# Swapping the halves for the rotary embedding by a matmul instead of by DMAs, and writing the saved residual rows in one run

## The chip, the core and the metric

The kernel runs on one core of a Trainium2 chip. The core has five engines with instruction streams of their own: TensorE (PE in the profile; its weight loads are PEld), VectorE (DVE), ScalarE (ACT), GpSimd (POOL) and SyncE (SP), which here issues nearly all DMAs. They meet only through semaphores. The metric is the device time of one execution in microseconds (us).

## The reference, cut to what matters

Two layers work on 1024 latent tokens and 256 context tokens of width 1024. Each layer has a mixing part and a feed-forward part (SwiGLU). The mixing part projects its input (`u @ w_in`) into heads of four kinds and closes with `@ w_out`. One kind is differential attention, whose queries and keys are turned by a rotary embedding:

```python
def _apply_rope(x, cos, sin):
    x1, x2 = jnp.split(x, 2, axis=-1)
    return jnp.concatenate([x1 * cos - x2 * sin, x1 * sin + x2 * cos], axis=-1)

    qA = _apply_rope(_heads_qk(qA_l), *rope_a)
    kA_all = jnp.concatenate([kA_ctx, _apply_rope(_heads_qk(kA_l), *rope_a)], axis=3)
    ...
    h_lat = h_lat + gm * _rms_norm(y_lat, g_post_mix[l])
    f_lat = _swiglu(_modulate(_rms_norm(h_lat, g_pre_ffn[l]), sf, cf), ...)
    h_lat = h_lat + gf * _rms_norm(f_lat, g_post_ffn[l])
```

Heads of differential attention are 32 wide. On the chip a feature is a partition, so x1 and x2 of a head are two neighbouring blocks of 16 partitions, and the embedding needs each row of 128 partitions once as it is and once with neighbouring blocks of 16 exchanged.

## The kernel before, in words

Activations lie feature-major in SBUF: `R[128, 32 rows, 1280 tokens]`. The rows are named by their bases H (residual), U, G and Y. A product of 128 output features with all tokens is a "unit": `gemm_unit` (line 696) takes one unit's weights (128 x 1024, split into two float16 parts `whi` and `wlo`) and issues, for each block of 512 tokens and each of the 8 input blocks, three matmuls. Weights come by `stage` (two buffers) from SP; ACT makes `whi` (`hi_part`), DVE makes `wlo` (`lo_part`, line 1680), and PE waits for `w_lo`. SP waits for `w_lo` of two units before it reuses a stage buffer. The order of instructions on each engine is written out by hand, and all engines run the same list of units.

**The attention units.** Units 16 to 21 of each layer's `w_in` (the A units, `A_UNITS`) are the queries, keys and values of differential attention: units 16 to 19 are the four rows to be rotated (`arow(0)` to `arow(3)`), units 20 and 21 the values. Layer 0 works on 1280 tokens everywhere, in chunks of 512, 512 and 256; in layer 1, rows 2 and 3 (units 18 and 19) cover 1024 tokens, in two chunks of 512. `rotary(l)` lists the chunks: 12 in layer 0 and 10 in layer 1. SP fetches the tables before them (lines 600 to 603): the two tables of cosine and sine (`ropeA`, 640 KB each) into X and `stk` into SW, all after `yb_done`, the last result of the retention part that runs ahead. Only DVE waits for these tables before the A units (line 2206); PE waits for them behind all six (line 1127).

The exchanged copy of a row is made by eight DMAs of 16 partitions each, SBUF to SBUF, from `arow(i)` into row G + i (line 614), as soon as ACT has moved the unit out of PSUM (`slot_free`). DVE multiplies this copy with the sine table into T (line 2214), multiplies the row with the cosine table in place (line 2215) and adds the two (line 2218, semaphore `rot`); ACT writes the high half (`rot_hi`) and DVE the low half (`rot_lo`).

A second rotary embedding, that of the retention heads, stands earlier in each layer (lines 986 to 992). It is done otherwise: after each unit PE multiplies two chunks by a permutation matrix `perm` in float32 into PSUM banks 6 and 7, and DVE reads the exchanged chunk there (lines 2049 to 2051).

**Saving the residual.** The first feed-forward pass (`gu`, part 0, first half of the tokens) has 16 units (0 to 15 here). While it runs, the residual rows H of the second half are finished (`GATE_SLOTS["rows"]`: rows 0 and 1 in slot 2, row 2 in slot 3, rows 3 and 4 in slot 4, rows 5, 6 and 7 in slots 5, 6 and 7; DVE line 1842, semaphore `h_rows`), and SP writes the eight rows of 640 KB to `h_save` in HBM, one behind each of the weight fetches of units 8 to 15 (lines 637 to 644). ACT waits for `h_saved` only before the next pass. In slot i DVE does first `lo_part` of unit i + 1, then the norm's steps of slot i, then the evacuation of unit i. In slot 9 the norm's step is the diagonal for the second normalization (lines 1783 and 1788, with a step of POOL between them), and PE spreads it (line 750) between unit 9 and unit 10.

Of the kernel before, what the change touches and what calls it, by code (L numbers as in the profile page):

```python
# [18 lines left out]
ALU = mybir.AluOpType  # L19
# [5 lines left out]
P = 128  # L25
D = 1024
KD = D // P
LAYERS = 2
CTX, LAT = 256, 1024
TOK = CTX + LAT  # L30
# [89 lines left out]
def build(nc, a, out):  # L120
    with ExitStack() as ctx:
# [71 lines left out]
        def xrow(i):  # L193
# [55 lines left out]
            a_tab=48, swapped=16 * 4 * (P // 16), rot=12, rot_hi=12, rot_lo=12, stk_ps=48, stk_act=24, stk_dve=24,  # L249
# [111 lines left out]
        SAVED = ((0,), (1,), (2,), (3,), (4,), (5,), (6,), (7,))  # L361
# [167 lines left out]
        def _(sp):  # L529
# [45 lines left out]
            for l in range(LAYERS):  # L575
# [28 lines left out]
                for i in range(4):  # L604
                    sp.wait_ge(S["w_lo"], unit0(l, "in") + ahead + i - 1)
                    sp.dma_start(stage[:, i % 2, :, :], a["w_in"][l][ahead + i]).then_inc(w_landed[i % 2], 16)

                    sp.wait_ge(S["slot_free"], unit0(l, "in") + 17 + i)
                    c0 = 0 if i < 2 else first_tok(l)
                    for b in range(P // 16):  # L610
                        if i and b == 0:

                            sp.wait_ge(S["swapped"], at("swapped", l) + 16 * i * (P // 16))
                        sp.dma_start(R[16 * b:16 * b + 16, G + i, c0:TOK], arow(i)[16 * (b ^ 1):16 * (b ^ 1) + 16, c0:TOK]
                                     ).then_inc(S["swapped"], 16)
# [18 lines left out]
                for q, nf in enumerate(FPARTS):  # L634
                    gu, down = a["w_gu"][l][2 * f0:2 * (f0 + nf)], a[f"w_down{q}"][l]
                    if q == 0:
                        ahead = 2 * nf - len(SAVED)
                        stream(unit0(l, "gu", q), ahead, KD, gu[0:ahead])
                        for x, rows in enumerate(SAVED):
                            stream_one(unit0(l, "gu", q) + ahead + x, KD, gu[ahead + x])  # L640
                            for d in rows:

                                sp.wait_ge(S["h_rows"], rows_before(4 * l + 1, 1) + d + 1)
                                sp.dma_start(h_save[d], R[:, H + d, :]).then_inc(S["h_saved"], 16)
# [48 lines left out]
        def _(pe):  # L693
# [280 lines left out]
            for l in range(LAYERS):  # L974
# [147 lines left out]

                pe.wait_ge(S["yb_sum"], at("yb_sum", l) + NTILE - tq)
                for u in range(A_UNITS):
                    gemm_unit(u0 + 16 + u, u % 2, KD, U, 0 if u < 2 or u >= 4 else t0)

                pe.wait_ge(S["a_tab"], at("a_tab", l) + 48)
# [544 lines left out]
        def _(dve):  # L1672
# [318 lines left out]
            for l in range(LAYERS):  # L1991
# [214 lines left out]
                dve.wait_ge(S["a_tab"], at("a_tab", l) + 48)  # L2206
                for v in range(A_UNITS):
                    lo_part(u0 + 16 + v + 1, (v + 1) % 2, KD)
                    for m, (i, c0, c1) in enumerate(rotary(l)):
                        if i != v - 1:  # L2210
                            continue
                        w, row = c1 - c0, arow(i)
                        dve.wait_ge(S["swapped"], at("swapped", l) + 16 * (i + 1) * (P // 16))
                        TT(T[:, 0:w], R[:, G + i, c0:c1], xrow(3)[:, c0:c1], ALU.mult)
                        own.link(TT(row[:, c0:c1], row[:, c0:c1], xrow(2)[:, c0:c1], ALU.mult))
                        if m:
                            dve.wait_ge(S["rot_lo"], at("rot_lo", l) + m)
                        TT(T[:, 512:512 + w], row[:, c0:c1], T[:, 0:w], ALU.add).then_inc(S["rot"], 1)
                        dve.wait_ge(S["rot_hi"], at("rot_hi", l) + m + 1)
                        TT(arow16(i, c0 + c1, 2 * c1), T[:, 512:512 + w], arow16(i, 2 * c0, c0 + c1),  # L2220
                           ALU.subtract).then_inc(S["rot_lo"], 1)
# [360 lines left out]
```

## Time and profile before

| what | value |
|---|---|
| median of 3 runs | 3365.28 us (3364.32 to 3373.95) |
| the profiled execution's own time | 3365.28 us |
| PE busy | 2931.6 us, 87% of the span |
| DVE busy | 2009.5 us, 60% |
| ACT busy | 1198.9 us, 36% |
| chain that ended last | PE 55%, issue 23%, DVE 15%, ACT 5% |
| mean granted clock of PE | 0.924 of full speed |

The span is the time from the first to the last instruction of the profiled execution. The chain is followed back from the last instruction to what released it. In a timeline, "x2" merges instructions that follow each other, and the brackets give the idle time of the engine ahead of the instruction and what ended it. A float32 matmul stands as two records in the profile.

### The profile page before, as it was taken

What the parts mean: (1) busy time and instruction counts of PE and PEld (TensorE: products, weight loads), DVE (VectorE), ACT (ScalarE), POOL (GpSimd) and SP (SyncE); (2) the same over time, 40 slices, a digit from 0 to 9 for tenths busy, and PEclk for the clock granted to TensorE, in tenths of its full rate; (3) what the DMA queues carried; (4) which work ended last, traced back from release to release, by engine and by line L of the source; (5) the groups of instructions that cost most, each with busy time, mean ns of one, the idle gap of its engine ahead of it and who ended that gap; (6) DMA issues with size and microseconds to landing.
All of it is one profiled execution on the core that took longest, in us unless ns stands there. A gap on an engine that the chain in (4) does not pass through costs nothing.

```text
span 3362.7 us, 46590 instructions
## 1 busy us (share of the span) xinstructions
PE 2931.6 (87%) x17578; PEld 1647.2 (49%) x17578; DVE 2009.5 (60%) x2788; ACT 1198.9 (36%) x2040; POOL 577.6 (17%) x434
## 2 busy tenths in 40 slices
PE   5798789777989999999997579689778899999997
PEld 2454554454545656757754234454554343444443
DVE  4883755787356413635645695656883575164765
ACT  5111214676344322313334311314774443232332
POOL 0500010000223501202212230010001234030221
PEclk8899769799999999999998789769998999999998
DMA  5110012111224321111131111012222242111133
GB/s 214 42 43 19 7 41 68 45 58 42 76 71 162 125 88 47 48 51 39 51 138 38 62 38 38 7 42 71 81 81 70 75 154 90 38 63 50 63 117 121
DMA packets 65855, 233.16 MB, mean 69 GB/s; under 512 B 8864, under 2 KB 9632, under 8 KB 65696
## 3 DMA queue, kind: packets, MB, share of 16 engines
q1 hardware_dynamic: 64544, 225.71, 20.2%
q10 hardware_dynamic: 1152, 5.24, 0.4%
q8 instruction: 110, 1.80, 0.2%
q14 instruction: 49, 0.40, 0.0%
HBM read 211.26 MB, written 14.68 MB: 67 GB/s over the span
## 4 chain that ended last, share of the span: by engine, by line
PE 55%; issue 23%; DVE 15%; ACT 5%; POOL 1%; DMA 1%; SPq 0%; DVEq 0%; POOLq 0%; ACTq 0%
PE PS L707 34%; PE PS L812 17%; DVE R L2018 4%; DVE wlo L1680 2%; ACT X L1330 1%; ACT R L1328 1%; DVE R L1842 1%; DVE R L1829 1%; ACT whi L1213 1%; DMA R<-in_w_ada 1%; POOL st L2400 1%; PE PS L1026 1%; DVE R L2140 1%; PE PS L741 1%; DVE X L2114 1%
## 5 line engine op out<-in xcount | busy, mean ns | idle before, releaser
L707 PE MATMUL PS<-R,whi 128*128 128x512 f16 (+1 forms) x5568 | 1522.2, 361 | 101.8 <-DVE wlo L1680 58.1
L707 PE MATMUL PS<-R,wlo 128*128 128x512 f16 (+1 forms) x2784 | 1003.0, 360 | 0.0
L707 PEld LDWEIGHTS PS<-R,whi 128*128 128x128 f16 x5568 | 544.1, 99 | 669.0 <-issue 73.9
L1680 DVE SCALAR_TENSOR_TENSOR wlo<-stage,whi 128x1024 f16<-128x1024 f32 (+1 forms) x204 | 278.8, 1367 | 399.6 <-ACT whi L1213 385.5
L812 PE MATMUL PS<-R,whi 128*128 128x256 f16 (+2 forms) x2352 | 510.2, 326 | 0.0
L707 PEld LDWEIGHTS PS<-R,wlo 128*128 128x128 f16 x2784 | 275.3, 99 | 272.6 <-issue 15.8
L812 PE MATMUL PS<-R,wlo 128*128 128x256 f16 (+2 forms) x1176 | 319.2, 326 | 0.0
L812 PEld LDWEIGHTS PS<-R,whi 128*128 128x128 f16 x2352 | 230.2, 98 | 151.9
L1213 ACT ACTIVATE whi<-stage 128x1024 f16<-128x1024 f32 (+1 forms) x204 | 210.4, 1031 | 138.8 <-PE PS L707 85.0
L2018 DVE SCALAR_TENSOR_TENSOR R<-X,small,R 128x1024 f32<-128x1024 f32 (+1 forms) x180 | 219.0, 1263 | 1.8
L2332 POOL TENSOR_TENSOR X<-X 128x512 f32<-128x512 f32 (+1 forms) x98 | 135.6, 1387 | 452.0 <-ACT X L1584 332.3
L1863 DVE TENSOR_REDUCE tiny<-PS 128x1 f32<-128x1280 f32 (+1 forms) x144 | 194.4, 1369 | 31.5 <-PE PS L840 29.2
L1709 DVE TENSOR_TENSOR X<-X,PS 128x256 f32<-128x256 f32 (+2 forms) x294 | 150.9, 549 | 97.7 <-PE PS L812 97.6
L1360 ACT ACTIVATE R<-PS,tiny 128x1280 f32<-128x1280 f32 (+1 forms) x144 | 178.2, 1238 | 11.1 <-DVE tiny L1870 8.8
L2449 POOL TENSOR_TENSOR X<-stage 128x512 f32<-128x512 f32 x28 | 36.0, 1286 | 796.8 <-DMA stage<-in_w_gu 796.8
L840 PE MATMUL PS<-R 128*128 128x512 f16 (+1 forms) x400 | 107.8, 380 | 62.7 <-ACT R L1371 49.7
L812 PEld LDWEIGHTS PS<-R,wlo 128*128 128x128 f16 x1176 | 115.1, 98 | 76.0
L858 PE MATMUL PS<-ident,R 128*128 128x128 f32 x656 | 114.1, 303 | 36.9 <-ACT R L1360 22.4
L1231 ACT ACTIVATE whi<-X 128x512 f16<-128x512 f32 x112 | 70.1, 627 | 193.1 <-PE PS L812 93.9
L2405 POOL TENSOR_TENSOR st<-st,tiny 128x4 f32<-128x4 f32 x18 | 18.1, 1008 | 667.2 <-DVE st L1894 667.2
L1693 DVE SCALAR_TENSOR_TENSOR wlo<-X,whi 128x512 f16<-128x512 f32 x112 | 91.0, 814 | 49.7 <-ACT whi L1231 49.7
L1371 ACT ACTIVATE R<-PS 128x512 f32<-128x512 f32 (+1 forms) x200 | 97.2, 521 | 54.6 <-PE PS L858 48.0
(222 smaller groups left out, 3318.2 us busy)
## 6 DMA issues: line engine op xcount, KB each, us to landing
stage<-in_w_gu SPq DMA_DIRECT2D x120, 512.0 KB, 3.7
X<-in_w_ada SPq DMA_DIRECT2D x60, 512.0 KB, 3.3
stage<-in_w_down SPq DMA_DIRECT2D x48, 512.0 KB, 3.4
stage<-in_w_in SPq DMA_DIRECT2D x44, 512.0 KB, 3.3
stage<-in_w_out SPq DMA_DIRECT2D x32, 512.0 KB, 3.3
T<-in_w_ada SPq DMA_DIRECT2D x20, 512.0 KB, 3.4
h_save<-R SPq DMA_DIRECT2D x16, 640.0 KB, 5.4
R<-h_save SPq DMA_DIRECT2D x16, 640.0 KB, 4.8
```

What stands on the lines that cost most here:

```text
L707: last = mm(slot(j, t0, t1)[:, c0 - t0:c1 - t0], w[:, j, k, :], row, start=(k == 0 and q == 0), stop=(k == K - 1 and q == 2))
L812: last = mm(s_bank(nf, t, o, n), w[:, j, k0 + k, :], row, start=(k == 0 and x == 0), stop=(k == PAIRS - 1 and x == 2))
L840: last = mm(slot(c)[:, k0:k1], Qst[:, 2 * h + c, bass.ds((t_first + r) * P, P)], Kst[:, 2 * h + c, k0:k1], start=True, stop=True)
L858: last = nc.tensor.transpose(o[:, i * P:(i + 1) * P], Wt[h % 2][:, (k0 + i) * P:(k0 + i + 1) * P], ident[:, :])
L1213: A(whi[:, j, 0:K, :], stage[:, j, 0:K, :], ACT.Copy, scale=WS).then_inc(S["w_hi"], 1)
L1360: A((P1, P2)[c][h % 2][:, 0:keys], slot(c)[:, 0:keys], ACT.Exp, scale=SCORE, bias=nbias[:, h % 2, c:c + 1], accum_out=den[:, h % 2, c:c + ...
L1371: A(WTb(h, p)[:, 0:w], turned(p, w), ACT.Copy).then_inc(s("wt"), 1)
L1680: STT(wlo[:, j, 0:K, :], stage[:, j, 0:K, :], WS, whi[:, j, 0:K, :], ALU.mult, ALU.subtract).then_inc(S["w_lo"], 1)
L1709: last = TT(s_temp(l, dst)[:, o:o + w], s_temp(l, src)[:, o:o + w], s_bank(nf, t, o, w), ALU.add)
L1863: red = RED(smax[:, h % 2, c:c + 1], slot(c)[:, 0:keys], AX.X, ALU.max)
L2018: STT(acc, src, wv, acc, ALU.mult, ALU.add).then_inc(S["conv"], 1)
L2332: TT(xrow(0)[:, a0:a1], xrow(0)[:, a0:a1], xrow(2 + d % 2)[:, a0:a1], ALU.add).then_inc(S[used], 1)
```

## The change

In the attention part, the eight DMAs for each row are gone. PE makes the exchanged copy instead: behind units 17, 18, 19 and 20 it multiplies the chunks of rows 0, 1, 2 and 3 by a permutation matrix `permA` in float32 into PSUM banks 6 and 7, in turn, and DVE reads it there. From the third chunk of a layer on, the matmul of chunk m waits for `rot` of chunk m - 2, which has read the same bank. `permA` is one more DMA of 64 KB behind `stk`, all waits on the tables ask for it too, and PE's wait on the tables now stands ahead of the A units. The weights of these units come from the plain loop `stream`.

In the first feed-forward pass SP fetches the weights of 10 units, waits for all eight rows of `h_rows`, issues the eight writes to `h_save` one behind the other, and fetches the weights of the other six units.

```diff
--- before.py
+++ after.py
@@ -246,7 +246,7 @@
             state_fwd=NTILE - 1,
             sc_ps=NTILE, masked=NTILE, y_ps=NTILE, y_mid=NTILE, y_sq=NTILE, y_var=NTILE, y_pow=NTILE, y_norm=NTILE,
             yt_ps=NTILE, yb_sum=NTILE, yb_hi=NTILE, yb_done=NTILE,
-            a_tab=48, swapped=16 * 4 * (P // 16), rot=12, rot_hi=12, rot_lo=12, stk_ps=48, stk_act=24, stk_dve=24,
+            a_tab=64, perm_ps=12, rot=12, rot_hi=12, rot_lo=12, stk_ps=48, stk_act=24, stk_dve=24,
             vt_ps=NTILE, vt_done=NTILE, g_tanh=2 * FPARTS[0], ffn_hi=2 * FPARTS[0], ffn_lo=2 * FPARTS[0],
             t_sum=4 * PAIRS, t_hi=4 * PAIRS, t_lo=4 * PAIRS,
             s_sum=4 * (NF - FPARTS[0]), s_hi=7 * (NF - FPARTS[0]), s_lo=7 * (NF - FPARTS[0]), s_done=7 * (NF - FPARTS[0]),
@@ -358,7 +358,6 @@
             return R_Y[:, bass.ds(half_tok(l) * i, half_tok(l))]
 
 
-        SAVED = ((0,), (1,), (2,), (3,), (4,), (5,), (6,), (7,))
         PRODUCTS = (0, "t2", "t3", "t1", "t4", 2, 3)
         READ = (None, 1, 2, 4, 5, 6, 7)
         S_SUMS = X[:, 3200:3200 + 2048].rearrange("p (s k m) -> p s k m", s=4, k=PAIRS)
@@ -601,18 +600,8 @@
                 for j in range(2):
                     sp.dma_start(xrow(2 + j), a["ropeA"][j]).then_inc(S["a_tab"], 16)
                 sp.dma_start(SW[:, 0:704], a["stk"]).then_inc(S["a_tab"], 16)
-                for i in range(4):
-                    sp.wait_ge(S["w_lo"], unit0(l, "in") + ahead + i - 1)
-                    sp.dma_start(stage[:, i % 2, :, :], a["w_in"][l][ahead + i]).then_inc(w_landed[i % 2], 16)
-
-                    sp.wait_ge(S["slot_free"], unit0(l, "in") + 17 + i)
-                    c0 = 0 if i < 2 else first_tok(l)
-                    for b in range(P // 16):
-                        if i and b == 0:
-
-                            sp.wait_ge(S["swapped"], at("swapped", l) + 16 * i * (P // 16))
-                        sp.dma_start(R[16 * b:16 * b + 16, G + i, c0:TOK], arow(i)[16 * (b ^ 1):16 * (b ^ 1) + 16, c0:TOK]
-                                     ).then_inc(S["swapped"], 16)
+                sp.dma_start(perm[:, :], a["permA"]).then_inc(S["a_tab"], 16)
+                stream(unit0(l, "in") + ahead, NIN - ahead, KD, a["w_in"][l][ahead:NIN])
                 stream(unit0(l, "out"), 2, KD, a["w_out"][l][0:2])
 
                 sp.wait_ge(S["stk_ps"], at("stk_ps", l) + len(stacks(l)))
@@ -634,14 +623,12 @@
                 for q, nf in enumerate(FPARTS):
                     gu, down = a["w_gu"][l][2 * f0:2 * (f0 + nf)], a[f"w_down{q}"][l]
                     if q == 0:
-                        ahead = 2 * nf - len(SAVED)
-                        stream(unit0(l, "gu", q), ahead, KD, gu[0:ahead])
-                        for x, rows in enumerate(SAVED):
-                            stream_one(unit0(l, "gu", q) + ahead + x, KD, gu[ahead + x])
-                            for d in rows:
-
-                                sp.wait_ge(S["h_rows"], rows_before(4 * l + 1, 1) + d + 1)
-                                sp.dma_start(h_save[d], R[:, H + d, :]).then_inc(S["h_saved"], 16)
+                        stream(unit0(l, "gu", q), 10, KD, gu[0:10])
+
+                        sp.wait_ge(S["h_rows"], rows_before(4 * l + 1, 1) + KD)
+                        for d in range(KD):
+                            sp.dma_start(h_save[d], R[:, H + d, :]).then_inc(S["h_saved"], 16)
+                        stream(unit0(l, "gu", q) + 10, 2 * nf - 10, KD, gu[10:2 * nf])
                         stream(unit0(l, "gu", q, 1), 2, KD, gu[0:2])
                         if l == 0:
 
@@ -1120,11 +1107,19 @@
                 turned_out(NTILE - tq - 1)
 
 
+                pe.wait_ge(S["a_tab"], at("a_tab", l) + 64)
                 pe.wait_ge(S["yb_sum"], at("yb_sum", l) + NTILE - tq)
                 for u in range(A_UNITS):
                     gemm_unit(u0 + 16 + u, u % 2, KD, U, 0 if u < 2 or u >= 4 else t0)
-
-                pe.wait_ge(S["a_tab"], at("a_tab", l) + 48)
+                    for m, (i, c0, c1) in enumerate(rotary(l)):
+                        if i == u - 1:
+                            pe.wait_ge(S["slot_free"], u0 + 16 + u)
+                            if m >= 2:
+
+                                pe.wait_ge(S["rot"], at("rot", l) + m - 1)
+                            mm(PS[:, 6 + m % 2, 0:c1 - c0], perm[:, :], arow(i)[:, c0:c1],
+                               start=True, stop=True).then_inc(S["perm_ps"], 1)
+
                 pe.wait_ge(S["rot"], at("rot", l) + len(rotary(l)))
                 for n, (m, i, j, c0, c1) in enumerate(stacks(l)):
                     w = c1 - c0
@@ -2203,15 +2198,15 @@
                         centre(n)
 
 
-                dve.wait_ge(S["a_tab"], at("a_tab", l) + 48)
+                dve.wait_ge(S["a_tab"], at("a_tab", l) + 64)
                 for v in range(A_UNITS):
                     lo_part(u0 + 16 + v + 1, (v + 1) % 2, KD)
                     for m, (i, c0, c1) in enumerate(rotary(l)):
                         if i != v - 1:
                             continue
                         w, row = c1 - c0, arow(i)
-                        dve.wait_ge(S["swapped"], at("swapped", l) + 16 * (i + 1) * (P // 16))
-                        TT(T[:, 0:w], R[:, G + i, c0:c1], xrow(3)[:, c0:c1], ALU.mult)
+                        dve.wait_ge(S["perm_ps"], at("perm_ps", l) + m + 1)
+                        TT(T[:, 0:w], PS[:, 6 + m % 2, 0:w], xrow(3)[:, c0:c1], ALU.mult)
                         own.link(TT(row[:, c0:c1], row[:, c0:c1], xrow(2)[:, c0:c1], ALU.mult))
                         if m:
                             dve.wait_ge(S["rot_lo"], at("rot_lo", l) + m)
```

On PE, at the start of the A units of layer 0. PS is PSUM, `PS<-ident,T` are the last transposes of the retention part, `PS<-R,whi` the first matmuls of unit 16. Before:

```order
L1110 MATMUL PS<-ident,T 128x128 x3
L707 MATMUL PS<-R,whi 128x512 [waits slot_free,w_lo,yb_sum]
L707 MATMUL PS<-R,whi 128x512
L707 MATMUL PS<-R,wlo 128x512
```

and after the change:

```order
L1097 MATMUL PS<-ident,T 128x128 x3
L694 MATMUL PS<-R,whi 128x512 [waits w_lo,slot_free,yb_sum,a_tab]
L694 MATMUL PS<-R,whi 128x512
L694 MATMUL PS<-R,wlo 128x512
```

The order is the same; the first matmul of unit 16 has the wait for the tables (`a_tab`) in addition.

On PE, between unit 17 and unit 18 of layer 0. `whi` and `wlo` are the weights, `perm` is the permutation matrix. Before:

```order
L707 MATMUL PS<-R,whi 128x256 x2
L707 MATMUL PS<-R,wlo 128x256
L707 MATMUL PS<-R,whi 128x512 [waits slot_free,w_lo]
L707 MATMUL PS<-R,whi 128x512
L707 MATMUL PS<-R,wlo 128x512
```

and after:

```order
L694 MATMUL PS<-R,whi 128x256 x2
L694 MATMUL PS<-R,wlo 128x256
L1120 MATMUL PS<-R,perm 128x512 [waits slot_free] x2
L1120 MATMUL PS<-R,perm 128x256 [waits rot,slot_free]
L694 MATMUL PS<-R,whi 128x512 [waits slot_free,w_lo]
L694 MATMUL PS<-R,whi 128x512
```

The three chunks of row 0 stand between the units, and the third waits for `rot`, which DVE gives.

On SP, in the first feed-forward pass of layer 0, from the weights of unit 8 on. `stage<-in_w_gu` is a fetch of one unit's weights, `h_save<-R` the write of one residual row. Before:

```order
L555 DMA stage<-in_w_gu 128x1024 [waits w_lo]
L644 DMA h_save<-R 128x1280 [waits h_rows]
L555 DMA stage<-in_w_gu 128x1024 [waits w_lo]
L644 DMA h_save<-R 128x1280 [waits h_rows]
L555 DMA stage<-in_w_gu 128x1024 [waits w_lo]
L644 DMA h_save<-R 128x1280 [waits h_rows]
```

and after, from the last fetch of the loop over the first 10 units on:

```order
L569 DMA stage<-in_w_gu 128x1024
L565 REGISTER_ALU
L565 COMPARE_AND_BRANCH
L630 DMA h_save<-R 128x1280 [waits h_rows]
L630 DMA h_save<-R 128x1280 x7
L565 UNCONDITIONAL_BRANCH
L565 ISA
L569 ISA [waits w_lo]
L569 DMA stage<-in_w_gu 128x1024
```

The fetch for unit 10 now stands behind all eight writes on SP's queue, where it had two of them ahead of it.

## Rows read from the trace of the kernel before

**Rows 1.** The page, its first line.
```profile
span 3362.7 us, 46590 instructions
```

**Rows 2.** Windows: busy time by engine, then granted clock, DMA share and GB/s.
```profile
478.40:554.00 75.60, 75.60 (x423) 41.24 (x422) 34.25 (x54) 16.12 (x22) 0.00 (x0) 1.00 0.38 86
2243.20:2313.50 70.30, 70.30 (x375) 36.51 (x374) 31.27 (x46) 15.02 (x19) 0.00 (x0) 1.00 0.38 91
```

**Rows 3.** Timeline (start, length) of PE, SP and DVE from 473 us, layer 0.
```profile
473.43 1.03 PE L707 MATMUL PS<-R,whi 128*128 128x512 f16 x2 [1.24 <-DVE R L2175]
...
475.17 0.43 SPq L603 DMA_DIRECT2D SW<-in_stk  x1
...
475.64 0.61 SPq L606 DMA_DIRECT2D stage<-in_w_in  x1
...
480.71 1.23 DVE L1680 SCALAR_TENSOR_TENSOR wlo<-stage,whi 128x1024 f16<-128x1024 f32 x1 [6.43 <-DMA SW<-in_stk]
```

**Rows 4.** Timeline, the same place in layer 1.
```profile
2238.53 1.03 PE L707 MATMUL PS<-R,whi 128*128 128x512 f16 x2 [1.24 <-DVE R L2175]
...
2246.16 1.23 DVE L1680 SCALAR_TENSOR_TENSOR wlo<-stage,whi 128x1024 f16<-128x1024 f32 x1 [6.79 <-DMA SW<-in_stk]
```

**Rows 5.** DMA issues: count, KB each, median us from issue to landing.
```profile
stage<-in_w_in SPq DMA_DIRECT2D x44, 512.0 KB, 3.3
...
SW<-in_swb SPq DMA_DIRECT2D x2, 384.0 KB, 5.5
...
perm<-in_permB SPq DMA_DIRECT2D x2, 64.0 KB, 5.3
```

**Rows 6.** Chain from 262 to 284 us: start, length, engine and line.
```profile
264.10 1.29 PE PS L991 x4
265.40 12.98 PE PS L707 x72
278.38 1.72 PE PS L991 x4
```

**Rows 7.** Timeline of DVE, first chunk of row 0, layer 0.
```profile
497.29 0.69 DVE L2214 TENSOR_TENSOR T<-R,X 128x512 f32<-128x512 f32 x1 [4.83 <-DMA R<-R]
...
498.62 0.69 DVE L2218 TENSOR_TENSOR T<-R,T 128x512 f32<-128x512 f32 x1
```

**Rows 8.** Line 2214's instructions: DVE's idle before them (us, times).
```profile
  DMA R<-R: 9.9, 2
```

**Rows 9.** Timeline of DVE, slots 7 and 9 of the feed-forward pass, layer 0.
```profile
1011.90 1.02 DVE L1842 SCALAR_TENSOR_TENSOR R<-R,vec 128x768 f32<-128x768 f32 x1
...
1018.01 1.23 DVE L1680 SCALAR_TENSOR_TENSOR wlo<-stage,whi 128x1024 f16<-128x1024 f32 x1
...
1020.76 0.96 DVE L1788 TENSOR_TENSOR X<-ident,per_tok 128x768 f32<-128x768 f32 x1 [1.44 <-POOL per_tok L2339]
```

**Rows 10.** Timeline of PE, start of unit 10, layer 0.
```profile
1023.97 0.59 PE L707 MATMUL PS<-R,whi 128*128 128x512 f16 x2
```

**Rows 11.** Timeline of DVE, slot 7, layer 1.
```profile
2709.01 0.75 DVE L1842 SCALAR_TENSOR_TENSOR R<-R,vec 128x512 f32<-128x512 f32 x1
```

**Rows 12.** Chain from 2715 to 2730 us, spread and unit 10, layer 1.
```profile
2720.58 0.86 PE PS L750 x2
2721.44 8.63 PE PS L707 x40
```

**Rows 13.** Window at the program's start: columns as in rows 2.
```profile
5.00:10.00 5.00, 0.00 (x0) 0.00 (x0) 0.00 (x0) 1.28 (x1) 0.00 (x0) 1.00 1.03 408
```

**Rows 14.** Line 644's writes to `h_save`.
```profile
DMA to landing us min/median/max: 4.7/5.4/7.4
```

**Rows 15.** Timeline, PE behind an idle stretch, and that stretch's window.
```profile
2641.13 1.87 PE L741 MATMUL PS<-ones,X 128*128 128x1 f32 x8 [9.22 <-POOL X L2332]
...
2643.00:2650.00 7.00, 7.00 (x27) 2.94 (x25) 0.98 (x3) 0.32 (x1) 1.02 (x1) 0.80 0.21 75
```

**Rows 16.** Chain, the unit that follows it.
```profile
2643.00 6.65 PE PS L707 x24
```

## The prediction, made before the changed kernel ran

> **What bounds the kernel now.** I read the page first: the span is 3362.7 us [rows 1], and PE holds most of the chain. So what counts is whether PE has a gap at the two places that the change touches. The windows answer for the attention units: in 75.60 us of layer 0 and 70.30 us of layer 1 PE is busy for the whole stretch, at a granted clock of 1.00 (the 2.4 GHz level) [rows 2]. Weights, exchanges by DMA and the rotation on DVE all lie beside it. The reader is to see that nothing taken away from DVE or from the DMA queue there can shorten anything, and that all that is put on PE is paid in full. The timeline then shows how each block begins: PE starts unit 16 at 473.43, while DVE's first step in the block waits until 480.71 for the table `stk` [rows 3]; in layer 1 the two are 2238.53 and 2246.16 [rows 4]. PE does not wait for the tables there. For the second place I read DVE and PE around unit 10 of the first feed-forward pass [rows 9 to 12]: PE goes from unit 9 over the spread straight into unit 10.
>
> **Term 1, the wait for the tables ahead of unit 16.** Before, DVE resumed at 480.71 and 2246.16, when `stk` had landed, and that hid behind unit 16. Now PE waits at the same point, and everything behind it on PE with it: unit 16, and by `units` and `slot_free` ACT and DVE too. `permA` is issued behind `stk`, where the fetch of weights stood before, 0.47 us later (475.17 and 475.64 [rows 3]). The same pair exists elsewhere: 384 KB and then `permB` of 64 KB land 5.5 and 5.3 us after their issues [rows 5], so, with an issue of 0.43 us between them [rows 3], the second lands about 0.3 us behind the first. Hence PE starts at 481.0 instead of 473.43, 7.6 us later, and at 2246.45 instead of 2238.53, 7.9 us later. Sum: 15.5 us. The floor is 7.3 + 7.6 = 14.9 (no added time for `permA`), the ceiling 17 (one more us in each layer).
>
> **Term 2, the matmuls on PE.** The retention rotation does the same operation with the same shapes: two chunks of 512 take 1.72 us of the chain, a chunk of 512 and one of 256 take 1.29 [rows 6]. So a chunk of 512 costs 0.86 and one of 256 costs 0.43. The change adds 8 + 8 chunks of 512 and 4 + 2 of 256: 16 x 0.86 + 6 x 0.43 = 16.3 us.
>
> To this comes a wait. In a row of three chunks the third waits for `rot` of the first, and that is three operations on DVE, from 497.29 to 499.31, 2.02 us [rows 7], which begin when the first matmul is out. The third matmul can start 0.86 + 0.15 (result to DVE) + 2.02 + 0.1 = 3.15 us after unit end, while the first two need only 1.72: 1.4 us idle. Six rows have three chunks (four in layer 0, two in layer 1), so 6 x 1.4 = 8.5 us. In the two-chunk rows of layer 1, both matmuls wait for chunks of the row before, which were finished while a unit of over 10 us ran, so they add no wait. Queued behind the waiting matmul are the next unit's matmuls, and for these ACT and DVE wait. A row of three costs 3.6 us, a row of two 1.7; together 4 x 3.6 + 2 x 3.6 + 2 x 1.7 = 25.0 us. I ask whether the weights become late next: DVE makes `wlo` of the unit after next behind the three chunks, which takes some 12 us from unit end (an estimate: twelve operations of at most 0.69 us [rows 7], three short turns by ACT, and one `whi`), and it is wanted after 3.6 plus a unit of 12.98 (10.4 in layer 1) [rows 6]. It is not late. Bounds: 16.3 if DVE were somehow ahead, and 29 if reading PSUM and the semaphores made each of the six waits 0.7 us longer.
>
> What is removed, 64 small DMAs, hid behind PE and gives nothing back.
>
> **Term 3, the eight writes ahead of unit 10's weights.** Slots 0 to 7 stay as they are. Row 7 is finished at 1012.92 (1011.90 + 1.02) [rows 9], and then SP issues eight writes. They and the fetch of unit 10 share one queue. How fast eight of 640 KB go in a row no row of before shows, as each write had a fetch ahead of it. The nearest rows are loads in a row, 408 GB/s with the DMA engines full [rows 13], which makes 655 KB / 408 = 1.61 us for each write. From the other side: a write issued 0.4 us behind a fetch (one issue) lands after 5.4 us [rows 14], so 5.8 after the fetch was issued, which alone needs 3.3 [rows 5]: up to 2.5 us for a write. I take 1.61, because both kinds move long pieces and the queue then stays full, and keep 2.5 as the upper end. The fetch for unit 10 lands at 1012.95 + 8 x 1.61 + 3.3 = 1029.1. Then: `whi` on ACT 1.1, `wlo` on DVE to 1.3 later (1031.5), then the diagonal. It ended 2.48 us after `wlo` did (1019.24 and 1021.72 [rows 9]), so 1034.0; then the spread, 1.5 x 0.86 for 768 tokens [rows 12] = 1.3: unit 10 starts at 1035.3 instead of 1023.97 [rows 10], 11.3 us later. Layer 1: rows done at 2709.76 [rows 11]; + 12.9 + 3.3 + 2.4 = 2728.4 for `wlo`; the diagonal is one of 512 tokens and about 0.6 shorter (an estimate), the spread 0.86 [rows 12]: unit 10 at 2731.2 instead of 2721.44 [rows 12], 9.8 us later. ACT and DVE catch up with unit 9 in the gap, worth about 1 us a layer afterwards. Sum: 21.1 - 2 = 19.1 us. With 2.5 us a write it would be 14 us more, 33. The lower end is 0, if the fetch did not stand behind the writes.
>
> Here the Trainium skill speaks, in DMA: Bandwidth & Descriptors, section Where 436 GB/s comes from: for transfers between HBM and SBUF the HBM side binds, at about 358 GB/s. The trace has 408 GB/s for loads [rows 13], so it disagrees for loads; for writes no run here shows it. By the page (an estimate) a write would take 1.83 us and the sum of all terms would be some 3.5 us higher.
>
> **Term 4, the clock.** After PE had sat idle for 9.22 us at 2641, it started below full speed; the window behind it has 0.80 between the 1.2 and the 2.4 GHz level [rows 15], and its first unit of 24 matmuls took 6.65 us [rows 16] where 24 of 40 matmuls in 8.63 take 5.2 [rows 12]. That is 1.5 us for a gap like those of term 3: 3 us for two. At term 1 PE came out of the retention part slow before too (1.03 us for its first two matmuls [rows 3] against 0.59 at the higher level [rows 10]), so nothing is added there.
>
> **The sum.** 15.5 + 25.0 + 19.1 + 3 = 62.6 us. The profiled execution took 3365.28 us, of which 3362.7 are span; it is also the median, so nothing has to be converted: 3365.3 + 62.6 = 3428 us.
>
> **Rivals.**
> - *The writes do not hold up the weights.* If fetches overtake writes, term 3 and 4 vanish: 3365.3 + 40.5 = 3406 us. For it: the DMA engines are idle for much of the pass. Against it: the longest of the writes took 7.4 us to land against a median of 5.4 [rows 14], which fits waiting behind others in the queue. Chance 0.10.
> - *The writes are slow.* Writes to HBM at 2.5 us each, and PE's short waits for `rot` cost a little clock too: 3428 + 14 = 3442 us, up to 3448. For it: the spacing behind a fetch, as worked out above. Against it: that spacing holds the start of a second transfer as well. Chance 0.17.
> - *The rotation was what held the stage, so the kernel gets faster.* DVE sat idle 9.9 us for the exchanged copies [rows 8]. If PE's full busy time in the attention units hid a pace set by DVE and the copies (its ends are modelled), those 9.9 us would come back, and the matmuls would run in time that was idle: 3355 us. It decides from the point at which `wlo` of the next unit is later than the end of the current one; in the rows units follow each other without a gap [rows 2], with DVE busy for 34.25 us of 75.60. Chance 0.02.
> - *The change moves work that is hidden anyway*, with `permA` early and the writes short: within 0.3% of 3365. PE would have to have slack in both places, and it has none. Chance 0.02.
>
> **How the numbers follow.** The forecast has 0.69: 3428 us, with 3414 to 3440 as its own range (terms 1 to 3 at modest shares of their bounds). With the rivals on both sides, 3406 to 3444 leaves out less than 2 in 10. A measurement of this kernel tells about 0.3%, 10 us, from no change. Slower by more than that: 0.69 + 0.10 + 0.17 = 0.96; within it 0.02; faster 0.02.
>
> **What would show it.** Term 1: PE idle for some 8 us ahead of unit 16, ended by the DMA of `permA`, twice. Term 2: 44 records of the new matmul line and, six times, an idle time of 1.4 us ended by DVE's third operation. Term 3: PE idle for 8 to 12 us ahead of the spread behind unit 9, with ACT's `whi` released by the DMA of the weights. Term 4: unit 10 in both layers longer than 5.2 us. The forecast is wrong if PE has no gap ahead of unit 10, if the gap is above 20 us, or if the added matmuls overlap with units.

## The result, and the profile after

The changed kernel takes 3433.57 us (median of 4 runs, 3430.08 to 3435.71); the kernel before, run beside it, 3368.45 us. The ratio is 1.019, with an interval of 1.0178 to 1.0202: slower, by 65 us of medians. The profiled execution took 3426.8 us, 61.5 more than that of before, against 62.6 forecast (3428 us); the median lies 5.6 us above the forecast. The times of the kernel before fall in two groups, about 3364 to 3368 and 3372 to 3374 us, so each experiment below is compared with the runs of before made beside it. Totals are given by medians; where terms are taken apart, spans of profiled executions are used.

The page of the changed kernel: first line, PE's busy time, and the shares of the chain that ended last.

```profile
span 3424.9 us, 46730 instructions
...
PE 2950.7 (86%) x17622; PEld 1655.2 (48%) x17622; DVE 2012.9 (59%) x2788; ACT 1200.2 (35%) x2040; POOL 577.4 (17%) x434
...
PE 52%; issue 24%; DVE 15%; ACT 5%; POOL 1%; DMA 1%; SPq 1%; DVEq 0%; POOLq 0%; ACTq 0%
```

PE is busy for 19 us more, but the span grew by 62.2 us [rows 1]: most of the loss is waiting. In the chain SP's queue has 1% now. Where PE waits, by what ended it (engine, line, releaser: us in total, times, longest):

```profile
PE PS L737 <- DVE X L1783: 30.9, 6, 11.3
...
PE PS L694 <- DMA perm<-in_permA: 18.1, 2, 9.3
...
PE PS L1120 <- DVE T L2213: 8.1, 6, 1.3
```

These are the three places of the forecast: the spread behind unit 9, the start of unit 16, and the third chunks. Two of the six waits of the first line are the gaps behind unit 9, 22.4 us together; the other four, 8.5 us, were there before:

```profile
PE PS L750 <- DVE X L1788: 8.5, 4, 2.7
```

PE's timeline of the changed kernel at the attention units of both layers (start, length; the idle time and its releaser in brackets; line 1134 is the first work behind the six units):

```profile
481.27 1.03 PE L694 MATMUL PS<-R,whi 128*128 128x512 f16 x2 [8.78 <-DMA perm<-in_permA]
...
509.27 1.88 PE L1120 MATMUL PS<-R,perm 128*128 128x512 f32 x4
...
512.49 0.67 PE L1120 MATMUL PS<-R,perm 128*128 128x256 f32 x2 [1.34 <-DVE T L2213]
...
576.11 1.03 PE L1134 MATMUL PS<-R,SW 128*128 128x512 f16 x4
...
2281.03 1.03 PE L694 MATMUL PS<-R,whi 128*128 128x512 f16 x2 [9.34 <-DMA perm<-in_permA]
...
2366.14 1.03 PE L1134 MATMUL PS<-R,SW 128*128 128x512 f16 x4
```

and the same work behind the units in the kernel before, in layers 0 and 1:

```profile
553.73 1.03 PE L1139 MATMUL PS<-R,SW 128*128 128x512 f16 x4
...
2313.38 1.03 PE L1139 MATMUL PS<-R,SW 128*128 128x512 f16 x4
```

Unit 16 of layer 0 starts 7.84 us later than in [rows 3] (481.27 - 473.43), the work behind the units 22.38 us later (576.11 - 553.73), so the block itself became 14.54 us longer.

Now the saves. The chain of the changed kernel through the gap in the first feed-forward pass of layer 0 (start, length):

```profile
1044.07 7.86 DMA stage<-in_w_gu
...
1051.95 1.06 ACT whi L1208
...
1054.41 1.34 POOL per_tok L2334
...
1055.78 0.97 DVE X L1783
...
1056.79 2.93 PE PS L737 x4
1059.72 10.38 PE PS L694 x42
```

The `wlo` of this unit stands in DVE's timeline:

```profile
1053.04 1.23 DVE L1675 SCALAR_TENSOR_TENSOR wlo<-stage,whi 128x1024 f16<-128x1024 f32 x1 [12.46 <-ACT whi L1208]
```

SP's timeline there, and how long SP was held by each issue of a write (min/median/max in ns):

```profile
1035.55 8.17 SPq L630 DMA_DIRECT2D h_save<-R  x8
1044.07 16.71 SPq L569 DMA_DIRECT2D stage<-in_w_gu  x4
```

```profile
L630 SPq DMA_DIRECT2D h_save<-R x16: 332/1209/1270, 1035.6 to 2768.2; - x16
```

The reader is to follow it from top to bottom: SP issues eight writes from 1035.55 on and the fetch for unit 10 at 1044.07; that fetch needs 7.86 us instead of 3.3 [rows 5], and only then do ACT's `whi`, DVE's `wlo` and diagonal, POOL's step and the spread follow. PE meanwhile, the spread in both layers:

```profile
1056.79 2.50 PE L737 MATMUL PS<-X,ones 128*128 128x512 f32 x3 [11.34 <-DVE X L1783]
...
2783.16 2.07 PE L737 MATMUL PS<-X,ones 128*128 128x512 f32 x2 [11.09 <-DVE X L1783]
```

and windows of the changed kernel (busy by engine, granted clock, DMA share, GB/s), while the writes run and while PE spreads:

```profile
1038.00:1044.00 6.00, 6.00 (x36) 3.50 (x35) 2.58 (x3) 0.60 (x1) 0.30 (x1) 1.00 1.02 410
...
1056.00:1060.00 4.00, 3.21 (x6) 1.53 (x7) 2.99 (x4) 1.82 (x3) 0.00 (x0) 0.50 0.28 114
```

The first window holds writes alone, as the fetch is issued only at 1044.07. The DMA engines are full in it (share 1.02) and move 410 GB/s, so 655 KB take 1.60 us. In the second window the spread ran at a granted clock of 0.50, the 1.2 GHz level.

### The profile page after: what moved, and what is told of

Read it like the earlier page. It is cut to its first block, busy times and chain, and to the rows that moved or that the text cites. A ratio compares the mean times of both kernels' runs of the same rounds, so it can differ in the third digit from the quotient of the medians.

```text
span 3424.9 us, 46730 instructions
## 1 busy us (share of the span) xinstructions
PE 2950.7 (86%) x17622; PEld 1655.2 (48%) x17622; DVE 2012.9 (59%) x2788; ACT 1200.2 (35%) x2040; POOL 577.4 (17%) x434
## 3 DMA queue, kind: packets, MB, share of 16 engines
q1 hardware_dynamic: 62784, 220.86, 18.3%
## 4 chain that ended last, share of the span: by engine, by line
PE 52%; issue 24%; DVE 15%; ACT 5%; POOL 1%; DMA 1%; SPq 1%; DVEq 0%; POOLq 0%; ACTq 0%
PE PS L694 32%; PE PS L799 17%; DVE R L2013 4%; DVE wlo L1675 2%; DVE R L1837 1%; ACT X L1325 1%; ACT R L1323 1%; DVE R L1824 1%; ACT whi L1208 1%; DMA R<-in_w_ada 1%; POOL st L2395 1%; PE PS L1013 1%; DVE R L2135 1%; PE PS L737 1%; DVE X L2109 1%
```

## The experiments

### The two parts of the change alone

`r1_swap_only` is the changed kernel with the saves of the kernel before:

```diff
-                        stream(unit0(l, "gu", q), 10, KD, gu[0:10])
-                        sp.wait_ge(S["h_rows"], rows_before(4 * l + 1, 1) + KD)
-                        for d in range(KD):
...
+                        for x, rows in enumerate(SAVED):
+                            stream_one(unit0(l, "gu", q) + ahead + x, KD, gu[ahead + x])
+                            for d in rows:
```

> The changed rotation alone (matmuls and PE's early wait for the tables), with the writes to h_save spread behind the weight fetches as before. My theory (the terms add up): terms 1 and 2, 15.5 + 25.0 = 40.5 us above the kernel before, some 3406 us by the profiled execution, and no idle time ahead of the spread behind unit 9. Rival (the terms are not separate: in the changed kernel one part covers some of the other): clearly other than 40, and then this and the next run would not add up to the whole difference of about 62 to 65 us.

`r2_saves_only` is the kernel before with the new order of the saves (the same lines the other way round).

> The eight writes in one run alone, with the rotation by DMAs as before. My theory (the fetch for unit 10 stands behind eight writes on SP's queue): PE idle 11 to 12 us ahead of the spread behind unit 9 in both layers, and 19 to 24 us above the kernel before with the clock's share. Rival (the gap comes from DMA bandwidth shared with the rest or from the exchanges' absence in the changed kernel): a gap of another size than the 11.3 and 11.1 us seen in the changed kernel.

Measured: 3407.22 us (ratio 1.0119, interval 1.0102 to 1.0136) and 3390.6 us (1.007, 1.0053 to 1.0087), with 3366.81 us for the kernel before beside them: 40.4 and 23.8 us. Together they make 64.2 us, the whole change 65.1: the parts add up. By spans they make 41.4 + 23.5 = 64.9, and the whole change 62.2. PE's waits of the first:

```profile
PE PS L697 <- DMA perm<-in_permA: 19.9, 2, 11.1
...
PE PS L1123 <- DVE T L2216: 8.1, 6, 1.3
```

The third chunks' wait for `rot` is that of the whole change; the wait for the tables is 1.8 us longer in this execution. The spread of the second, in layers 0 and 1:

```profile
1036.67 2.93 PE L748 MATMUL PS<-X,ones 128*128 128x512 f32 x4 [11.44 <-DVE X L1786]
...
2743.15 2.07 PE L748 MATMUL PS<-X,ones 128*128 128x512 f32 x2 [9.92 <-DVE X L1786]
```

The same gaps open without any matmul by `permA`, so the writes alone make them, and the rival in which writes do not hold up the weights is out.

### The wait for the tables behind unit 17

`r3_late_table_wait` takes `r1_swap_only` and moves PE's wait to where `permA` is first read:

```diff
-                pe.wait_ge(S["a_tab"], at("a_tab", l) + 64)
                 for u in range(A_UNITS):
...
                             pe.wait_ge(S["slot_free"], u0 + 16 + u)
+                            if m == 0:
+                                pe.wait_ge(S["a_tab"], at("a_tab", l) + 64)
```

> The first run's kernel with PE's wait for the tables moved from ahead of unit 16 to ahead of the first matmul by perm, behind unit 17. My theory (term 1 is that wait alone, since DVE's and ACT's waits hide behind unit 16): 15 to 16 us less than the first run, about 25 us above the kernel before. Rival (DVE's first lo_part waits for the same tables, so unit 17 would then be late instead): only part of it comes back, with PE idle ahead of unit 17.

Measured: 3389.49 us (3388.27 to 3391.1; ratio 1.0064, interval 1.0047 to 1.0081), 17.7 us under `r1_swap_only`. PE's start of unit 16, layer 0, and its waits:

```profile
475.98 1.03 PE L697 MATMUL PS<-R,whi 128*128 128x512 f16 x2 [1.24 <-DVE R L2174]
```

```profile
PE PS L1124 <- DVE T L2217: 8.0, 6, 1.3
```

The idle time ahead of unit 16 is 1.24 us, as in [rows 3]. Of the 19.9 us of `r1_swap_only` 2 x 1.24 had been there before, so this wait is 17.4 us shorter. The span is only 15.0 us shorter (3404.1 - 3389.1), as PE's waits for other things came out longer in this execution, most of all the one for the fetches of `in_w_ada`, 24.1 us instead of 22.0. The tables do not turn up as a wait behind unit 17: they had landed during unit 16.

### The third chunk behind the next unit's first block

`r4_third_chunk_late` adds to that a hook in `gemm_unit`, by which the third chunk of a row is issued behind the first 512 tokens of the next unit:

```diff
+                        if c0 == t0:
+                            for f in between:
+                                f()
...
+                    gemm_unit(u0 + 16 + u, u % 2, KD, U, 0 if u < 2 or u >= 4 else t0, between=late)
+                    now = [m for m, c in enumerate(rotary(l)) if c[0] == u - 1]
+                    for m in now[:2]:
+                        swap(m)
+                    late = [lambda m=m: swap(m) for m in now[2:]]
```

> The third run's kernel with the matmul of each third chunk moved behind the first 512 tokens of the next unit, when rot of the first chunk is long given. My theory (a row of three chunks costs 2.14 us of matmul and 1.34 us of waiting): the six waits go, 8 us less than the third run, and 16 to 17 us above the kernel before, all of it matmul time. Rival (the waits only stand where PE would wait for lo_part of a later unit anyway): no gain, and idle time ahead of the units instead.

Measured: 3379.28 us (3377.66 to 3383.33; ratio 1.0033, interval 1.0021 to 1.0046), 10.2 us under `r3_late_table_wait` where 8 were expected (10.3 by spans, of which 2.0 are the wait for `in_w_ada`, 22.1 us here); its span of 3378.8 us is 16.1 over that of before. Row 0's third chunk on PE, layer 0:

```profile
503.61 1.88 PE L1124 MATMUL PS<-R,perm 128*128 128x512 f32 x4
...
510.51 0.59 PE L1124 MATMUL PS<-R,perm 128*128 128x256 f32 x2
```

It starts 5 us behind the first two and has no idle time ahead of it, and the list of PE's waits has none for `rot` in these matmuls any more. What is left of the rotation is the bare matmuls: 16.1 us by spans, against 16 x 0.86 + 6 x 0.43 = 16.3. By medians it is 12.5 us, with an interval of 7.1 to 15.5, a little under both figures, so the agreement to 0.2 us is finer than the runs can show.

### Fewer writes ahead of a fetch, and later ones

`r5_saves_behind_12` is `r2_saves_only` with 12 fetches before the eight writes instead of 10; `r6_saves_4_and_4` has four writes behind 10 fetches and four behind 12:

```diff
-                        for d in range(KD):
+                        for d in range(4):
                             sp.dma_start(h_save[d], R[:, H + d, :]).then_inc(S["h_saved"], 16)
-                        stream(unit0(l, "gu", q) + 10, 2 * nf - 10, KD, gu[10:2 * nf])
+                        stream(unit0(l, "gu", q) + 10, 2, KD, gu[10:12])
+                        for d in range(4, KD):
+                            sp.dma_start(h_save[d], R[:, H + d, :]).then_inc(S["h_saved"], 16)
+                        stream(unit0(l, "gu", q) + 12, 2 * nf - 12, KD, gu[12:2 * nf])
```

> The second run's kernel (rotation by DMAs) with the eight writes in one run behind the fetches of 12 units instead of 10. My theory (the burst does harm by what stands behind it on the queue and when that is wanted): the burst is issued when unit 8's evacuation is under way, some 16.2 us later the fetch for unit 12 lands, which is wanted only two units later, so the gap shrinks to 0 to 2 us in layer 0 and 3 to 5 us in layer 1: 3 to 8 us above the kernel before. Rival (a burst of 5.2 MB costs its time wherever it stands, by bandwidth or by SP's issue): about 24 us again.

> The second run's kernel with four writes ahead of the fetch for unit 10 and four behind the fetch for unit 11. My theory (each write ahead of the fetch costs 1.6 us of landing): the gap ahead of the spread is 11.3 - 6.4 = about 5 us, 9 to 12 us above the kernel before in all. Rival (2.5 us a write): the gap shrinks by 10 us and is nearly gone.

Measured: 3377.59 us (ratio 1.0034, interval 1.0015 to 1.0052) and 3385.57 us (1.0055, 1.0037 to 1.0073), beside 3372.52 us of before; by spans 10.9 and 12.5 us. By medians that is 5.1 us, within the 3 to 8 expected (its five times spread over 14 us), and 13.1 us, 1 above the 9 to 12 expected. The gaps with four writes, layers 0 and 1:

```profile
1030.77 2.50 PE L751 MATMUL PS<-X,ones 128*128 128x512 f32 x3 [5.70 <-DVE X L1789]
...
2731.95 2.08 PE L751 MATMUL PS<-X,ones 128*128 128x512 f32 x2 [4.16 <-DVE X L1789]
```

Against `r2_saves_only`, four writes fewer take 11.44 - 5.70 = 5.74 and 9.92 - 4.16 = 5.76 us from the gap. So the gap grows with the writes ahead of the fetch, and the rival of 2.5 us a write, by which 10 us would have gone, is out. The 5.7 us make 1.44 us a write, less than the 1.60 of the window above. The two arrangements differ in more than the four writes: here the fetch for unit 11 and four more writes stand close behind the fetch for unit 10, which needs 7.56 us to land behind only four writes. That they share the engines with it is my reading, and no run separates it:

```profile
1018.35 7.56 DMA stage<-in_w_gu
```

With all eight behind 12 fetches (SP, then PE in both layers, then the fetch in the chain):

```profile
1019.88 8.69 SPq L641 DMA_DIRECT2D h_save<-R  x8
```

```profile
1040.55 0.61 PE L705 MATMUL PS<-R,whi 128*128 128x512 f16 x2 [4.26 <-DVE wlo L1678]
...
2741.57 1.03 PE L705 MATMUL PS<-R,whi 128*128 128x512 f16 x2 [3.29 <-DVE wlo L1678]
```

```profile
1028.91 9.24 DMA stage<-in_w_gu
```

The gap in layer 0 was put at 0 to 2 us and is 4.26, so this expectation missed. I had let the writes begin when row 7 is finished; SP reaches them only at 1019.88, behind the fetch for unit 11. The fetch for unit 12 then lands 18.3 us behind the first write (1038.15 - 1019.88) where I had put 16.2, with the fetch for unit 11 still under way when the writes begin. The place of the writes among the fetches moves the loss but does not remove it, as long as they stand in one run.

### The exchange in the retention part by DMA, the change the other way round

The changed kernel put on PE what a DMA had done beside it. The retention part does on PE what a DMA could do. `r7_retention_by_dma` is the kernel before with that exchange made by four DMAs of 32 partitions for each chunk, from R into T:

```diff
+                    for b in range(4):
+                        sp.dma_start(T[32 * b:32 * b + 32, 512 * (m % 2):512 * (m % 2) + c1 - c0],
+                                     R[32 * (b ^ 1):32 * (b ^ 1) + 32, row, c0:c1]).then_inc(turned_b[m % 2], 16)
...
-                        mm(PS[:, 6 + m % 2, 0:c1 - c0], perm[:, :], R[:, row, c0:c1],
-                           start=True, stop=True).then_inc(S["roped_ps"], 1)
...
-                        TT(T[:, 0:c1 - c0], PS[:, 6 + m % 2, 0:c1 - c0], xrow(3)[:, c0:c1], ALU.mult)
+                        TT(x, x, xrow(3)[:, c0:c1], ALU.mult)
```

> The opposite of the change, made at the other rotary embedding, on the kernel before: the 22 chunks of the retention rotation are exchanged by four DMAs of 32 partitions each into T, and PE's 22 float32 matmuls by perm are gone. My theory (such a matmul is paid in full where PE never stops, 0.86 and 0.43 us): 16 us less than the kernel before, about 3350 us, if the copies land in time. Rival (the exchanges are late or DVE is the pace there): no gain, with DVE idle for the DMAs ahead of its multiplication by the sine table, and PE waiting for lo_part.

Measured: 3359.67 us (3348.92 to 3360.33, 9 runs) against 3372.52 us; ratio 0.9965, interval 0.9953 to 0.9977. It is the fastest kernel of the study. Its chain from 223.89 us on:

```profile
223.89 77.68 PE PS L730 x431
```

One stretch of units without the matmuls of 1.72 and 1.29 us between them that [rows 6] show. The 22 matmuls are 16.3 us, and the interval of the ratio is 7.8 to 15.9 us, so a little less than all of it came back. But its span of 3358.3 us was only 4.4 under that of before. The windows from 700 to 800 us, in layer 0's attention, of before and of this one:

```profile
700.00:800.00 100.00, 77.10 (x781) 51.81 (x779) 84.12 (x119) 72.53 (x152) 4.03 (x4) 0.95 0.19 62
```

```profile
700.00:800.00 100.00, 77.89 (x735) 52.67 (x734) 81.07 (x114) 69.86 (x145) 4.03 (x4) 0.90 0.18 62
```

The attention of layer 0 took 265.7 us here (572.4 to 838.1) and 257.7 us before (577.9 to 835.6), at a lower granted clock. Either an earlier start lowers the clock there, which would be a price of the new version, or it was that execution's own. Two more runs, with the DMAs in one layer each (`BY_DMA = 1` and `BY_DMA = 0`), tell this apart:

> The kernel before with the retention part's exchange by DMA in layer 1 alone. In layer 1 ten chunks leave PE: 8 x 0.86 + 2 x 0.43 = 7.7 us by my rate for the matmul; layer 0 is untouched. Theory A (what leaves PE comes back in full, and the rest of the run with the exchange by DMA in both layers was given back in layer 0's attention, which then ran at a clock of 0.90): 7 to 8 us under before, and layer 0's attention takes 257 to 258 us as before. Theory B (the exchange by DMA costs something in place, a wait of DVE or of the weights, so that only part comes back in each layer): 3 to 6 us under before, and a gap or a longer unit in layer 1's retention part.

> The same in layer 0 alone. Twelve chunks leave PE: 8 x 0.86 + 4 x 0.43 = 8.6 us; the step behind the retention units starts 6 to 8 us earlier than before. Theory A (attention of layer 0 runs at a lower clock when it starts earlier): attention takes some 265 us instead of 258 and the kernel is within 2 us of before in the executions where it does, 6 to 8 us under before in the others. Theory B (attention does not depend on its start, the 265 us were that one execution's own): 6 to 8 us under before throughout, attention at 257 to 258 us.

Measured: 3366.9 us (ratio 0.9979, interval 0.997 to 0.9989) and 3366.38 us (0.9983, 0.9972 to 0.9993), against 3373.27 us beside them; spans 3357.4 and 3354.3, 5.3 and 8.4 under that of before. The first feed-forward unit behind the attention, of `r9_retention_dma_layer0`:

```profile
826.13 1.03 PE L734 MATMUL PS<-R,whi 128*128 128x512 f16 x2 [1.09 <-DVE R L1935]
```

Its attention began at 569.4, earlier than in `r7_retention_by_dma`, and took 256.7 us. So an earlier start by itself does not lower the clock. The ten other profiled executions bear this out: their attention of layer 0 starts between 569.4 and 600.2 us and takes 256.6 to 258.4 us. The 265.7 us stand alone, so they belong to that execution as far as one can tell, and without those 8 us the span would lie 12 under that of before, close to the 12.9 us by medians.

`r9_retention_dma_layer0` fits its theory B. `r8_retention_dma_layer1` decides nothing: 6.4 us lie between its theories A (7 to 8) and B (3 to 6), with an interval of 3.7 to 10.1. By medians the two layers bring 6.4 and 6.9 us, together 13.3, and both at once 12.9: they add up. Of the 16.3 us of matmuls taken off PE, some 3 us did not come back. A part of it shows in layer 0, where PE waits behind the last retention unit until DVE has turned the last chunk, 6.08 us in `r7_retention_by_dma` instead of 4.78 before:

```profile
307.63 6.94 PE L1026 MATMUL PS<-R,ones 128*128 128x512 f32 x12 [6.08 <-DVE R L2068]
```

```profile
313.42 6.76 PE L1010 MATMUL PS<-R,ones 128*128 128x512 f32 x12 [4.78 <-DVE R L2051]
```

There DVE's turn is what PE waits for, so the last 1.3 us of matmuls had cost nothing. Where the rest stays these runs do not show.

## Why the prediction was right, step by step, and where its sizes were off

The shift of one work against the same work before, read at four points, splits the 62.2 us by terms. For the end of each first feed-forward half, first and last instruction of the matmul line behind it, before and after:

```profile
L812 PE MATMUL PS<-R,whi x2352: 269/326/379, 1311.2 to 3249.6; 128*128 128x256 f16 x131, 128*128 128x512 f16 x65
```

```profile
L799 PE MATMUL PS<-R,whi x2352: 269/326/379, 1345.6 to 3312.6; 128*128 128x256 f16 x131, 128*128 128x512 f16 x65
```

and the finishing of row 7 after, answering to [rows 9, 11]:

```profile
1034.51 1.02 DVE L1837 SCALAR_TENSOR_TENSOR R<-R,vec 128x768 f32<-128x768 f32 x1
...
2760.50 0.75 DVE L1837 SCALAR_TENSOR_TENSOR R<-R,vec 128x512 f32<-128x512 f32 x1
```

| stretch | terms | forecast | measured |
|---|---|---|---|
| start to row 7, layer 0 | 1 and 2 | 7.6 + 14.4 = 22.0 | 1034.51 - 1011.90 = 22.6 |
| to line 799, layer 0 | 3 and 4 | 11.3 - 1 + 1.5 = 11.8 | 34.4 - 22.6 = 11.8 |
| to row 7, layer 1 | 1 and 2 | 7.9 + 10.6 = 18.5 | 51.5 - 34.4 = 17.1 |
| to line 799, layer 1 | 3 and 4 | 9.8 - 1 + 1.5 = 10.3 | 63.0 - 51.5 = 11.5 |
| to the end | none | 0 | 62.2 - 63.0 = -0.8 |

**Term 1** was 15.5 us; PE's idle time ahead of unit 16 grew by 8.78 - 1.24 = 7.5 and 9.34 - 1.24 = 8.1, 15.6 us. `permA` landed as its twin `permB` let expect, and `r3_late_table_wait` gave it back whole.

**Term 2** was 25.0 us; the blocks grew by 14.54 us in layer 0 and by 2366.14 - 2313.38 - (2281.03 - 2238.53) = 10.3 in layer 1, 24.8 us. Its wait was put at 1.4 us and is 1.34, six times; its matmuls were put at 16.3 and are 16.1 by the span of `r4_third_chunk_late`. The price of the operation came from its twin elsewhere in the kernel, and that is why it held. Four times 0.216 us, the fp16 matmul of 512 columns (0.59 us for two overlapping records, 40 in 8.63 us [rows 12]), gives the same 0.86. The Trainium skill, page FP8 and Floating Point Precision, section TensorE Precision Notes, has true FP32 as four passes through the PE array; the traces agree.

**Term 3** reckoned the landing of unit 10's weights at 16.2 us behind the first write (8 x 1.61 + 3.3); it was 16.4 (1035.55 to 1051.93), so (16.4 - 3.3) / 8 = 1.63 us a write, and 1.60 by the 410 GB/s of the window. The steps behind the landing followed as set out: the diagonal ended 4.8 us behind it, where 4.9 were forecast. By the rule cited from the Trainium skill (DMA: Bandwidth & Descriptors, section Where 436 GB/s comes from) a write would have taken 1.83 us, an estimate from its 358 GB/s, which that section derives as half of an HBM stack that two cores share. Both readings are under it, so for writes too the trace of this kernel, which runs on one core, disagrees, as it did for loads. The gaps themselves were 11.3 and 11.1 us against 11.3 and 9.8. The 1.3 us too few in layer 1 are in the landing of the fetch, 17.6 us behind the first write (2761.28 to 2778.87); in layer 1 of `r2_saves_only` it was 16.4 and the gap 9.9. What made this one landing longer is open.

**Term 4** is the term that was mis-sized: 1.5 us a gap, 3 in all, and it measures 4.3. I reckoned it for unit 10 alone. But the spread runs first, at the clock level to which the idle time had brought PE. From the start of the spread over the start of unit 10 to the first matmul of unit 10 at the higher level, in both layers:

```profile
1059.51 1.06 PE L694 MATMUL PS<-R,whi 128*128 128x512 f16 x2
...
1062.82 0.59 PE L694 MATMUL PS<-R,whi 128*128 128x512 f16 x2
...
2785.03 1.06 PE L694 MATMUL PS<-R,whi 128*128 128x512 f16 x2
...
2786.80 0.59 PE L694 MATMUL PS<-R,whi 128*128 128x512 f16 x2
```

In layer 0 the spread takes 1059.51 - 1056.79 = 2.72 us instead of the 1.3 forecast, and the first nine matmuls of unit 10 take 3.31 us where nine at the higher level take 1.94: 2.8 us together. In layer 1 it is 1.87 us instead of 0.86 [rows 12], and 1.77 us for six matmuls where 1.3 would do: 1.5 us. The same reading gives 2.0 and 2.1 us in `r2_saves_only`.

**How the sum came so close.** It was partly luck. The gaps were 22.4 us where 21.1 were forecast, and the clock 4.3 instead of 3. The catching-up behind the gaps, put at 2 us, was larger too: 22.4 + 4.3 less the 23.3 us measured in the two rows of the table for terms 3 and 4 is 3.4 us. The rest was made good by 1.4 and 0.8 us too little in the third and the last row, which no term explains. In `r2_saves_only` it is 21.4 + 4.0 - 23.5 = 1.9 us, so the size of the catching-up is known no better than to 1 or 2 us. By medians the change costs 65.1 us and not 62.2, since the profiled execution is the fastest of the changed kernel's.

**The rivals.** Writes that do not hold up the weights: out by the gaps, in three kernels. Slow writes: out by 1.60 to 1.63 us each. The rotation as what held the stage: out by the 24.8 us that the blocks grew. Hidden anyway: out by the ratio.

## What to carry to other kernels

Work moved from a DMA to an engine that is full costs its whole duration (for matmuls of 16.3 us 16.1 by spans and 12.5 by medians), unless that engine waits at that place anyway; and a wait put on that engine costs what stood behind it; both can be summed beforehand if the same operation already runs somewhere in the kernel. Long writes in a run on the queue that also fetches delay the next fetch by their bytes over the rate of the full DMA engines (here 1.6 us for 640 KB); one behind each fetch they opened no gap ahead of the spread. And the loss shows the gain the other way round: where the full engine does something that a DMA could do beside it, as the retention part's exchange, take it off; here that brought 12.9 of 16.3 us.

## What the runs showed of the hardware that I had not expected

- In a run of writes the first two issues held SP for 0.3 to 0.4 us, the third for 0.92 and each later one for about 1.2 (332/1209/1270 ns above; eight issues took 8.17 us where one takes 0.43 [rows 3]). So such a run delays not only the transfers behind it but all that SP has to issue. SP still ran ahead of the transfers, with 1.25 us from issue to issue against 1.60 us that a write takes.
- The same stretch of attention, with the same instructions, took 257.7 us at a granted clock of 0.95 and 265.7 us at 0.90 between 700 and 800 us, though nothing ahead of it in the program explains the difference (256.6 to 258.4 us in the ten other executions, one of which starts earlier still). One profiled execution of this kernel can be off by 8 us in a part that a change does not touch, so a difference of spans is not to be read more finely without looking at such parts.
